# Eight of twelve adaLN modulation chunks summed over rows by VectorE during the gated unit and the MLP

## What was changed

The state-space part now multiplies 16 slots (chunks 2 to 5, one slot in each half) and folds once, at its end. Its queue asks for the first two halves' rotation tables ahead of the further slots. The other eight chunks, 16 units of 512 columns, come as 64 loads of 512 KB into two buffers, asked for on the weight queue between the MLP's and the gated unit's weight pieces. VectorE adds each of the 8 row blocks, times silu(c), to a running sum for the prompt and one for the sample: 256 operations over 128 x 512, put between its own steps in the gated unit and the MLP. Once in each of the 8 MLP turns TensorE sums two units over the 128 partitions in four matmuls of 512 columns; in the last turn four more matmuls turn the result, and the bias, the ones and the coefficients are put in for these chunks. The values of silu(c) lie in the slots of the last modulation chunk until then. `ada` is called once in each half, between kernel rows and states.

```diff
@@ -51,10 +51,13 @@
 NMOD = 14
 WC = 256
 NSL = D // WC
-ADAS, ADA_SLOTS = 3, (NMOD - 2) * (D // WC)
+ADAS, ADA_SLOTS = 3, 16
 GROUP = 32
-UB = 12
+UB = ADA_SLOTS // 2
+SOON = 2 * KT + UB * 4
 SCT0 = NC2 * (UB - 1)
+LATE_UNITS, LATE_PARTS = 2 * (NMOD - 2) - UB, 4
+PERIODS = LATE_UNITS // 2
 HOT = 16
 BLOCKS = NCK // HOT
 EARLY = 8
...
@@ -621,6 +625,14 @@
     return w.rearrange("(k p) n -> p k n", p=P)[:, 4 * part:4 * part + 4, first:first + 512]
 
 
+def late_part(a, q):
+
+    unit, part = divmod(q, LATE_PARTS)
+    layer, first = divmod(2 * D + (UB + unit) * 512, 6 * D)
+    w = a["w_ada"][layer] if layer < 2 else a["w_ada_kv"]
+    return w.rearrange("(k p) n -> p k n", p=P)[:, 2 * part:2 * part + 2, first:first + 512]
+
+
 def ssm_block(nc, a, m):
 
 
...
@@ -708,12 +718,11 @@
                     sp.dma_start(rot[half * NP:(half + 1) * NP, b], m.both[src]).then_inc(rot_in[b], 16)
 
             for n in range(HALVES):
-                for k in range(PER):
-                    if ADAS + PER * n + k < ADA_SLOTS:
-                        load_ada(ADAS + PER * n + k)
                 if n == 0:
                     spread_tables(0)
                     spread_tables(1)
+                if ADAS + n < ADA_SLOTS:
+                    load_ada(ADAS + n)
                 if n + 2 < HALVES:
                     spread_tables(n + 2)
             for dst, src in glu_halves(a, m.wraw0[:], 0):
...
@@ -838,13 +844,11 @@
             def ada(n):
 
                 unit, part = divmod(n, 2)
-                if n == 2 * UB:
-                    pe.wait_ge(apart_ready, 1)
                 pe.wait_ge(ada_in[n % ADAS], 16 * (n // ADAS + 1))
                 for j in range(LANES):
-                    first = SCT0 + (4 * part + j) * GROUP - NC2 * (unit % UB)
+                    first = SCT0 + (4 * part + j) * GROUP - NC2 * unit
                     q = pe.matmul(AD[j * GROUP:(j + 1) * GROUP, :], m.sct[:, first:first + GROUP], ring[:, n % ADAS, j, :],
-                                  start=(n % (2 * UB) == 0), stop=(n % (2 * UB) == 2 * UB - 1))
+                                  start=(n == 0), stop=(n == ADA_SLOTS - 1))
                 q.then_inc(ada_used, 1)
 
             def transposes(n):
...
@@ -941,20 +939,14 @@
                 if k < HALVES:
                     transposes(k)
                 if k < HALVES:
-                    ada(PER * k)
                     kernel_rows(k)
-                    ada(PER * k + 1)
+                    ada(k)
                     states(k)
                 if 1 <= n <= HALVES:
                     outputs(n - 1)
-                if k < HALVES:
-                    ada(PER * k + 2)
-                if k == HALFWAY:
-                    pe.wait_ge(gelu_out, n)
-                    fold(0)
 
             pe.wait_ge(gs_out, KT)
-            fold(1)
+            fold()
             pe.wait_ge(state_kept, HALVES)
             pe.transpose(m.ps[0:G, 0, 0:P], last_state, m.ident[:]).then_inc(st_done, 1)
             pe.wait_ge(ss_ready, 1)
@@ -1224,29 +1216,38 @@
         pe.wait_ge(self.dve_low, i + 1)
 
 
-def modulations(v, ch, m):
+def modulations(v, ch, m, first, last, plus):
 
     tt, ts = v.tensor_tensor, v.tensor_scalar
-    LATE = (NMOD - 2) * KT
-    bat = m.bat[:, 2 * KT:NMOD * KT].rearrange("p (t o) -> p t o", o=1).to_broadcast([P, LATE, NC2])
-    ch(tt(m.modt[:, 2 * KT:NMOD * KT, :], m.modt[:, 2 * KT:NMOD * KT, :], bat, ALU.add))
+    bat = m.bat[:, first:last].rearrange("p (t o) -> p t o", o=1).to_broadcast([P, last - first, NC2])
+    ch(tt(m.modt[:, first:last, :], m.modt[:, first:last, :], bat, ALU.add))
     md = lambda j, w=1: m.modt[:, j * KT:(j + w) * KT, :]
-    for j, w in ((2, 1), (4, 2), (7, 2), (10, 2)):
-        ts(md(j, w), md(j, w), 1.0, None, ALU.add)
-    ch(ts(md(13), md(13), 1.0, None, ALU.add))
-
-
-def coefficients(v, ch, m):
+    for j, w in plus:
+        q = ts(md(j, w), md(j, w), 1.0, None, ALU.add)
+    ch(q)
+
+
+def coefficients(v, ch, m, norms):
 
     tt, ts = v.tensor_tensor, v.tensor_scalar
     md = lambda j, w=1: m.modt[:, j * KT:(j + w) * KT, :]
-    for n, scale, shift in ((0, 4, 3), (1, 13, 12), (2, 10, 9)):
+    for n, scale, shift in norms:
         g, b = (m.lnt[:, o + n * KT:o + (n + 1) * KT].rearrange("p (t o) -> p t o", o=1).to_broadcast([P, KT, NC2]) for o in (0, 32))
         tt(m.cs[:, n], md(scale), g, ALU.mult)
         ch(tt(m.cb[:, n], md(scale), b, ALU.mult))
         ch(tt(m.cb[:, n], m.cb[:, n], md(shift), ALU.add))
-    ts(m.cs[:, 3], md(7), 1.0 / ALPHA, None, ALU.mult)
-    v.tensor_copy(m.cb[:, 3], md(6))
+
+
+def query_coefficients(v, ch, m):
+
+    md = lambda j, w=1: m.modt[:, j * KT:(j + w) * KT, :]
+    v.tensor_scalar(m.cs[:, 3], md(7), 1.0 / ALPHA, None, ALU.mult)
+    ch(v.tensor_copy(m.cb[:, 3], md(6)))
+
+
+def gains(v, ch, m):
+
+    ts = v.tensor_scalar
     ts(m.lna[:, 0:24], m.lnt[:, 0:24], ALPHA, None, ALU.mult)
     ts(m.lna[:, 32:56], m.lnt[:, 32:56], ALPHA, None, ALU.mult)
     v.tensor_copy(m.lna[:, 24:32], m.lnt[:, 24:32])
@@ -1285,6 +1286,13 @@
         lam_sum, masked = S("lam_sum"), S("masked")
         turned, copied = S("turned"), S("copied")
         modulated, chain = S("modulated"), S("dve")
+        late_in, late_added, late_summed = [S("late_in0"), S("late_in1")], S("late_added"), S("late_summed")
+        late_ones, late_kept, late_turned, late_out = S("late_ones"), S("late_kept"), S("late_turned"), S("late_out")
+        late_raw = [x[:].rearrange("p (k n) -> p k n", n=512) for x in (m.tail, m.mask)]
+        flat = [x[:].rearrange("p k t -> p (k t)") for x in (m.xo, m.oh)]
+        late_sum = [x[:, 0:NC2 * 512].rearrange("p (b n) -> p b n", n=512) for x in flat]
+        pick, late_fold = flat[0][:, NC2 * 512:NC2 * 512 + 2 * GROUP - 1], flat[1][:, NC2 * 512:NC2 * 512 + GROUP]
+        STEPS = LATE_PARTS * 2 * NC2
         norm0, norm1 = Norm(S, "n0", 0, 3), Norm(S, "n1", 1, 0)
         rows_turned, rows_copied, pads = S("rows_turned"), S("rows_copied"), S("pads")
 
@@ -1362,8 +1370,24 @@
                 else:
                     st.load(sp, KV0 + n, pieces(KV0 + n), st.lo_ready, cut_of[before] + 1)
 
+            def load_late(first, last):
+
+                for q in range(first, last):
+                    if q >= 2:
+                        sp.wait_ge(late_added, 4 * (q - 1))
+                    sp.dma_start(late_raw[q % 2], late_part(a, q)).then_inc(late_in[q % 2], 16)
+
+            after = {2: 0, 3: 0, 4: 1, 5: 2, 6: 1, 7: 1, W1: 1, W1 + 1: 1, W1 + 2: 1}
+            load_late(0, 2)
+            asked = 2
             for n in range(2, KV0):
                 st.load(sp, n, pieces(n))
+                more = after[n] if n in after else (1, 1, 2, 4)[(n - W1 - 3) % 4]
+                more = min(more, LATE_UNITS * LATE_PARTS - asked)
+                load_late(asked, asked + more)
+                asked += more
+            assert asked == LATE_UNITS * LATE_PARTS
+            sp.wait_ge(late_added, LATE_UNITS * STEPS)
             fd = a["s_dist"]
             sp.dma_start(m.mask[:], a["c_keymask"][0].partition_broadcast(P)).then_inc(mask_in, 16)
             sp.dma_start(m.ptab[:], a["page_table"][0].partition_broadcast(P)).then_inc(page_in, 16)
...
@@ -1510,7 +1542,17 @@
                 if e > 0:
                     st.cut_hi(act, W1 + 4 * e + 1, down_done, e * DOWN)
                 half = up_end(e, 0)
-                squares(e, 4 if e == 0 else 0, half)
+                if e == LAST:
+                    squares(e, 0, 2)
+                    act.wait_ge(late_summed, PERIODS)
+                    act.copy(m.tail[:, 0:512], m.ps[:, 7, :]).then_inc(late_kept, 1)
+                    squares(e, 2, 4)
+                    act.wait_ge(late_turned, 1)
+                    act.copy(m.modt[:, SOON:, :].rearrange("p (u j) b -> p j u b", j=4),
+                             m.ps[:, 6, 0:4 * GROUP].rearrange("p (j u b) -> p j u b", j=4, b=NC2)).then_inc(late_out, 1)
+                    squares(e, 4, half)
+                else:
+                    squares(e, 4 if e == 0 else 0, half)
                 st.cut_hi(act, W1 + 4 * e + 2, up_done, e * UP + half)
                 squares(e, half, UP)
                 st.cut_hi(act, W1 + 4 * e + 3, up_done, (e + 1) * UP)
@@ -1550,6 +1592,30 @@
                 v.wait_ge(pair_out, p + 1)
                 gated_add(v, ch, m, prod[:, p % 2], 2, t, n, x_done, tmp[:])
 
+            def late(count):
+
+                nonlocal steps
+                for i in range(steps, steps + count):
+                    unit, r = divmod(i, STEPS)
+                    k, b = divmod(r, NC2)
+                    if i % 4 == 0:
+                        v.wait_ge(late_in[i // 4 % 2], 16 * (i // 8 + 1))
+                    if r == 0 and unit >= 2:
+                        v.wait_ge(late_summed, unit // 2)
+                    total, w = late_sum[unit % 2][:, b, :], late_raw[i // 4 % 2][:, k % 2, :]
+                    factor = m.late_cond[:, k, b:b + 1]
```

(103 more changed lines are left out.)

## The program it belongs to

```python
sc = jax.nn.silu(c)
for layer in range(DEPTH):
    mod = (sc @ p['w_ada'][layer] + p['b_ada'][layer]).reshape(nb, 1, N_MOD, D_MODEL)
    shift_m, scale_m, gate_m = mod[:, :, 0], mod[:, :, 1], mod[:, :, 2]
    shift_f, scale_f, gate_f = mod[:, :, 3], mod[:, :, 4], mod[:, :, 5]
    h = x * (1.0 + scale_m) + shift_m
    # layer 0: out = state-space mixer(h) and gated unit; layer 1: differential attention
    x = _layer_norm(ALPHA * x + (1.0 + gate_m) * out, p['ln_g'][layer, 0], p['ln_b'][layer, 0])
    h = x * (1.0 + scale_f) + shift_f
    hid = jnp.square(jax.nn.relu(h @ p['mlp_w1'][layer]))
    x = _layer_norm(ALPHA * x + (1.0 + gate_f) * (hid @ p['mlp_w2'][layer]),
                    p['ln_g'][layer, 1], p['ln_b'][layer, 1])
    if layer == N_A_LAYERS - 1:
        mkv = (sc @ p['w_ada_kv'] + p['b_ada_kv']).reshape(nb, 1, 2, D_MODEL)
        hkv = x * (1.0 + mkv[:, :, 1]) + mkv[:, :, 0]
```

## Where the time went without the edit

| | |
|---|---|
| time, median of 3 runs (us) | 1833.25 (1829.35 to 1834.38) |
| time of the profiled execution, and its span on the slowest core (us) | 1832.57, 1830.8 |
| spans of the 8 cores (us) | 1815.2 to 1830.8 |
| TensorE matmul busy | 1626.4 us, 89% |
| VectorE busy | 713.3 us, 39% |
| ScalarE, GpSimd busy | 422.8 us (23%), 497.7 us (27%) |
| HBM read | 170.64 MB, 94 GB/s over the span |
| issue to landing, median: ring (1 MB), rotation table (256 KB), MLP weights (1 MB) | 8.5, 3.9, 16.2 us |

### One profiled run, no edit

How to read it: one execution, slowest core, us unless ns; L and a number is a source line. 1 busy time by engine, 2 the same in 40 slices (tenths; PEclk the granted TensorE clock), 3 DMA queues, 4 the chain that set the end, 5 groups by cost and what they waited for, 6 DMA issues and landing times. The chain is left out here.

```text
span 1830.8 us, 26254 instructions; the slowest of 8 cores (1815.2 to 1830.8 us)
## 1 busy us (share of the span) xinstructions
PE 1626.4 (89%) x11282; PEld 1502.5 (82%) x11282; DVE 713.3 (39%) x1247; ACT 422.8 (23%) x648; POOL 497.7 (27%) x336
## 2 busy tenths in 40 slices
PE   4657777869999899999999999999989999777997
PEld 2334554669998799999999999999979999466997
DVE  5667777812114652323232323231374111473102
ACT  2213232332114522121212121212152000151100
POOL 3723113012332443333333333323432121320000
PEclk9978888979999899999999999999999999798998
DMA  8378778650110111111111111111111021427970
GB/s 226 102 211 249 236 235 265 201 163 25 47 47 24 47 47 47 47 47 47 47 47 47 48 46 52 43 59 50 41 47 47 30 78 58 119 93 231 294 280 13
DMA packets 139750, 186.66 MB, mean 102 GB/s; under 512 B 6129, under 2 KB 96593, under 8 KB 139636
## 3 DMA queue, kind: packets, MB, share of 16 engines
q1 hardware_dynamic: 121108, 170.98, 30.2%
q10 hardware_dynamic: 16496, 7.87, 1.8%
q0 software_dynamic: 2032, 6.13, 1.1%
HBM read 170.64 MB, written 1.72 MB: 94 GB/s over the span
## 5 line engine op out<-in xcount | busy, mean ns | idle before, releaser
L1096 PE MATMUL ps<-hhi,first_whi 128*128 128x344 f32 x1344 | 436.3, 325 | 11.9 <-DVE first_wlo L1081 8.3
L1097 PE MATMUL ps<-hhi,first_wlo 128*128 128x344 f32 x1344 | 431.5, 321 | 0.0
L1098 PE MATMUL ps<-hlo,first_whi 128*128 128x344 f32 x1344 | 431.4, 321 | 0.0
L1096 PEld LDWEIGHTS ps<-hhi,first_whi 128*128 128x128 f32 x1344 | 255.1, 190 | 14.5 <-DVE first_wlo L1081 8.6
L1097 PEld LDWEIGHTS ps<-hhi,first_wlo 128*128 128x128 f32 x1344 | 254.7, 190 | 1.2 <-issue 0.7
L1098 PEld LDWEIGHTS ps<-hlo,first_whi 128*128 128x128 f32 x1344 | 254.7, 190 | 0.0
L1096 PE MATMUL ps<-kk,first_whi 128*128 128x344 f32 x768 | 247.1, 322 | 1.7 <-POOL first_wlo L1081 1.1
L1098 PE MATMUL ps<-kk,first_whi 128*128 128x344 f32 x768 | 245.5, 320 | 0.0
L1097 PE MATMUL ps<-kk,first_wlo 128*128 128x344 f32 x768 | 244.4, 318 | 0.0
L1081 POOL TENSOR_TENSOR first_wlo<-first_wraw,first_whi 128x2048 fp32r<-128x2048 f32 x26 | 120.2, 4624 | 255.8 <-ACT first_whi L1075 255.8
L1559 DVE SCALAR_TENSOR_TENSOR pair<-ps,pair 128x344 f32<-128x344 f32 x96 | 49.6, 517 | 292.3 <-ACT pair L1466 290.9
(11 more groups left out here) (438 smaller groups left out, 2276.1 us busy)
## 6 DMA issues: line engine op xcount, KB each, us to landing
ring<-w_ada_in SPq DMA_DIRECT2D x43, 1024.0 KB, 8.5
e_raw<-mlp_w_in SPq DMA_DIRECT2D x32, 1024.0 KB, 16.2
wraw<-mlp_w_in SPq DMA_DIRECT2D x16, 1024.0 KB, 5.5
first_wraw<-mlp_w_in SPq DMA_DIRECT2D x16, 1024.0 KB
r_rot<-both SPq DMA_DIRECT2D x32, 256.0 KB, 3.9
ring<-w_ada_kv_in SPq DMA_DIRECT2D x8, 1024.0 KB, 8.9
first_wraw<-w_kv_in SPq DMA_DIRECT2D x6, 1024.0 KB
wada<-w_ada_in SPq DMA_DIRECT2D x5, 1024.0 KB, 15.6
```

The source lines that it names most:

```text
L1096: pe.matmul(out, lhs[0], rhs[0], start=first, stop=False)
L1097: pe.matmul(out, lhs[1], rhs[0], start=False, stop=False)
L1098: return pe.matmul(out, lhs[0], rhs[1], start=False, stop=last)
```

## Expected

No engine was taken to fill the state-space part; TensorE was taken to bound the gated unit and MLP. Terms -8 -2 -9 +12 = -7 us, perhaps a few more from less early DMA traffic, gave 1824 us, range 1801 to 1842.

## On the chip

Slower: a run takes 4.2% more time than it did.

The changed kernel takes 1908.82 us (median of 4 runs, 1907.47 to 1914.09) against 1832.56 us for the kernel before: a ratio of 1.0423, with a 95% interval of 1.0408 to 1.0438. It is 76 us slower, and 1824 us had been forecast.

What follows compares the result with a forecast made beforehand.

Steps and rivals of the forecast that it cites:

- a gain of 8 us in the loop of the state-space part: State-space halves: removing modulation slots from TensorE saves only 0.5 us a half, 8 us in all.
- hidden: Gated unit and MLP: VectorE's 256 additions, about 0.69 us each, 176 us over more than 1,000 us, add no time.
- strongest other way: Lower TensorE clock loses 2 us a half; VectorE or its loads sometimes delay the MLP: 1845 us; chance of slower 0.19.
- 2 us at a fold: State-space part: the first fold, no longer needed, was counted as 2 us saved.
- a third of itself: State-space half: the first removed slot covered ScalarE's input copy, giving back perhaps a third; a slot costs 1.4 us.
- 9 us were forecast from the rotation tables: Start of state-space part: with tables first, VectorE's 10.8 us and TensorE's 3.4 us waits shrink, gaining 9 us together.
- less DMA traffic early: Early in the kernel: fewer loads may give a few more us beyond the summed -7 us.
- sum of -7 us: Whole kernel: loop -8, first fold -2, tables first -9, TensorE's sums with turning +12, together -7 us.
- 12 us were forecast with the turning: TensorE: eight sums over partitions at about a slot each, plus turning, cost some 12 us, fully on the path.

## Review

### Why the prediction was wrong

The forecast was 1824 us, about 9 us faster; measured were 1908.82 us against 1832.56. Two of its steps failed: the additions and their loads, put at nothing, cost 51.6 us, and the removed work, put at a gain of 8 us in the loop of the state-space part, came out as a loss of 13.2 us.

**The main cause: VectorE waited for its late loads, in the MLP.** The forecast had VectorE's 256 additions spread over more than 1,000 us with room beside them, "hidden", at 176 us of work. The additions took more, 236 us on the slowest core (0.92 us each, not 0.69), and VectorE's busy time rose by 191 us, but that is not what failed: with only two of the 64 late loads made, all additions kept, the MLP came down from 788.0 to 742.3 us. What failed was to look at engine time only, and not at when each addition gets its data. The late loads stand in SyncE's program between weight pieces, and each weight piece waits there until GpSimd has cut an older one. A late load behind it waits too, though its buffer is free. With two buffers there was no reserve (more buffers were not tried): VectorE stood about 11 us fifteen times (169 us), and since it also frees the PSUM banks, TensorE stood 35.8 us and then ran a while at 1.2 GHz. With one more late load asked for in the first MLP turn, which puts all later ones one place ahead, 7.7 us of these waits were left and the two stages together fell by 51.6 us: 70% of the 73.6 us that the mean spans had grown. The forecast's strongest other way did name it ("VectorE or its loads holding up the MLP now and then"), but gave it a minor part: with the clock it came to 1845 us. The Trainium skill, on its page DMA: Bandwidth & Descriptors, section Anatomy of one DMA, where it says what the fixed time of a transfer is made of, says that a semaphore wait is made by the issuing sequencer before dispatch; the trace agrees, with the load asked for at 975.80 us, 0.4 us after the weight piece ahead of it, for a buffer free since 959.

**The state-space part: the clock took back the removed work.** The forecast counted 8 us saved in the loop and 2 us at a fold. In truth ten halves went from 171.0 to 184.2 us, with a mean granted clock of 0.77 instead of 0.88 (130 to 340 us). The forecast priced the first removed slot by whether it lay on the path, "a third of itself", and left the clock to its strongest other way, at 2 us a half; measured are 1.3 us a half (13.2/10). The slot had a second use: it kept TensorE running from the transposes through ScalarE's copy of the inputs, so that 2.4 GHz came back before the kernel rows and the states. Without it TensorE waited 0.8 us more there and did the kernel rows at 1.2 GHz (1.89 us, and 1.04 us with the slot's place filled). The mean times of the groups from 135 to 400 us add up to about that (an estimate): in a half the wait grew by 0.8 us, the kernel rows by 0.5, the slot that stayed by 0.7, the states by 0.3 and the transposes by 0.3, and the removed slot took 1.4 us away. Matmuls that do no needed work, put back at this one place, made the state-space part 10.9 us shorter (289.7 against 300.6 us). The same matmuls after the outputs, ahead of the wait for VectorE, changed nothing (302.0 us, clock 0.76); at both places they gave 285.0 us and a clock of 0.88. So it is not only how much TensorE works that counts, but where. The Trainium skill's page TensorE: Matmul & The Clock Gate, section HAM oscillation, describes a loop whose wait in each turn makes the next turn's matmuls start at half rate. The trace agrees, for every second half or so: in the changed kernel the transposes after waits of 4 to 5 us took 1.09 us, where they take 0.63 us at full clock. The page's remedy, to arrange the work so that TensorE stays busy, helped here behind the wait; ahead of it alone it did not.

**The start was right in kind, and a little smaller.** 9 us were forecast from the rotation tables asked for ahead of the modulation slots; the first scan came 6.3 us earlier, and this reordering alone, on the kernel before, made the state-space part 7.1 us shorter. It is the one part of the change that was seen to pay by itself, and the two others hide it. The 2 us for the fold left out cannot be told apart. The first four halves were 5.1 us shorter too, of which the reordering alone gave 0.7; which other part of the change did it was not tried, and neither was the forecast's "less DMA traffic early", which moved its sum of -7 us to the 1824 us.

**TensorE's sums came within their price, but the MLP kept more.** 12 us were forecast with the turning. Each of the eight sums takes about 1.05 us of TensorE, 8.5 us in all, but with the late loads in time the two MLP stages are still 10.1 + 6.7 = 16.8 us longer than before. At the end of the first turn's up groups TensorE then waits 3.0 us for GpSimd's cut (before 0.6), and early in its down groups 3.6 us for VectorE (before 0.5). That the denser VectorE work in this turn delays both was read from the waits and not tried by itself.

The parts together: the late loads' waits +51.6, what is left in the MLP +16.8, the loop of the state-space part +13.2, the start -6.3; the remaining -1.7 us are the first halves (-5.1), the last ones (+1.8) and the other stages. Without the two faults the change would still not gain: 1897.3 us of mean span less 51.6 and 10.9 is 1834.8, against 1823.7 before; with both places filled it would be 1830.1. Neither sum was run as one kernel.

### What to carry to other kernels

Work given to an engine that is half idle is hidden only if its data are there too: follow each load through the program of the engine that asks for it, and see which wait of another stream stands ahead of it; where the loads of two streams share an in-order queue, ask for the less urgent one a place earlier. Before matmuls are taken from a loop that waits, see what they bridge: those that keep TensorE running between a long wait and the costly part can be worth more than their own time, while those ahead of the wait gave nothing by themselves (and 4.7 us once the others were there).

### What the runs showed of the hardware

- VectorE's late additions (128 x 512, two SBUF inputs) took 0.74 us in the down groups, where GpSimd is mostly idle, but 1.24 us in the mean for the 64 from buffer `mask` into `xo`, which in the MLP fall into the up groups, and 3.88 us for one beside a GpSimd subtraction of 4.6 us. GpSimd's subtractions stayed at 4.65 us (before 4.62). The Trainium skill's GPSIMD Engine Reference, section Specifications, says that GpSimd shares its SBUF interfaces with VectorE, with contention where a VectorE instruction has two SBUF inputs; the trace agrees in kind. What this cost in the MLP no run separates; it is at most a part of the 16.8 us.
- 64 loads of 512 KB beside the weight stream, 80 against 42 GB/s, changed the MLP by no more than 0.1 us.
